# Regrouping the prompt blocks of a two-chain decoder step: blocks 0 and 1 in the first chain, blocks 2, 3 and the sample in the second

## The edit

The groups become `[0, 1]` and `[2, 3, SMP]`. Counts that were written for one block in the first chain are written with `FIRST`, the number of its blocks. Blocks 0 and 1 have their head norms and transposes ahead of the first chain; those of blocks 2, 3 and the sample stay beside it. Block 0's expert rows get new places in the second chain: the u rows up to the sample's memory values (mv 0), the v rows from mv 4 to router step 13. Block 1's top-16 results get 512 columns of their own.

```diff
-          ("r3", 2560), ("ring", 3 * 2048), ("s", 1104), ("toe", 2048), ("g", 1024), ("t", 4096)]
+          ("r3", 2560), ("ring", 3 * 2048), ("s", 1104), ("toe", 2048), ("g", 1024), ("t", 4096), ("tv", 512)]
...
-GROUPS = ([0], list(range(1, NB)))
+GROUPS = ([0, 1], [2, 3, SMP])
+FIRST = len(GROUPS[0])
...
-        U_PLACES = ([("mix", i) for i in (0, 2, 4, 5, 6)] + [("mq", i) for i in (0, 1, 2, 4, 5, 6)]
-                    + [("cross", b) for b in (1, 2, 2, 3, 4)])
-        V_PLACES = ([("mk", b) for b in (1, 3, 5, 7)] + [("mv", b) for b in (2, 5)] + [("mo", i) for i in (0, 2, 4, 6)]
-                    + [("router", x) for x in (0, 2, 4, 6, 8, 10)])
-        GELU_PLACE, TURN_PLACE = ("cross", 4), ("mk", 0)
+        U_PLACES = ([("mix", i) for i in (0, 1, 3, 4)] + [("mq", i) for i in (0, 1, 3, 4)] + [("cross", b) for b in (2, 3, 4)]
+                    + [("mk", b) for b in (0, 2, 4, 6)] + [("mv", 0)])
+        V_PLACES = ([("mv", b) for b in (4, 6)] + [("mo", i) for i in (0, 1, 3, 4)]
+                    + [("router", x) for x in (0, 1, 3, 4, 6, 7, 9, 10, 12, 13)])
+        GELU_PLACE, TURN_PLACE = ("mv", 1), ("mv", 3)
...
-            head_sqrt(0, 0, 1)
-            xt_block(N_MIX, 0)
-            head_sqrt(1, 1, NBLK)
+            for b in GROUPS[0]:
+                head_sqrt(b, b, b + 1)
+            for b in GROUPS[0]:
+                xt_block(TURN + b, b)
+            head_sqrt(FIRST, FIRST, NBLK)
...
-            head_norm(0, 0, 1, SQ)
+            for b in GROUPS[0]:
+                head_norm(b, b, b + 1, SQ)
...
-                    head_norm(1, 1, NBLK, SQ)
+                    head_norm(FIRST, FIRST, NBLK, SQ)
...
-            pe.wait_ge(s["mix_ready"], 1)
-            turn(N_MIX, mixed_pieces(0), ROWS[0])
+            for b in GROUPS[0]:
+                pe.wait_ge(s["mix_ready"], b + 1)
+                turn(TURN + b, mixed_pieces(b), ROWS[b])
...
                     pe.wait_ge(s["mkT_done"], 4)
-                    mixed_aside(1)
...
-                        pe.wait_ge(s["co_taken"], b + 1)
+                        pe.wait_ge(s["co_taken"], prompt[-1] + 1)
```

More of the change, by code:

```diff
@@ L372, in build @@
         TURN = 7
-        N_MIX = TURN
         N_EV = {}
-        n = TURN + 1
+        n = TURN + FIRST
         for g, blocks in enumerate(GROUPS):
@@ L429, in build @@
         JUNK = at("ring", 0, 1024)
-        TVF = [at("r2", 5120, NSUB * TOPK)] + [at("xtm", NSUB * TOPK * i, NSUB * TOPK) for i in range(NB - 1)]
-        TIFB = [at("r2", 5376, NSUB * TOPK)] + [at("xtm", 1024 + NSUB * TOPK * i, NSUB * TOPK) for i in range(NB - 1)]
+        TVF = ([at("r2", 5120, NSUB * TOPK), at("tv", 0, NSUB * TOPK)]
+               + [at("xtm", NSUB * TOPK * i, NSUB * TOPK) for i in range(NB - FIRST)])
+        TIFB = ([at("r2", 5376, NSUB * TOPK), at("tv", NSUB * TOPK, NSUB * TOPK)]
+                + [at("xtm", 1024 + NSUB * TOPK * i, NSUB * TOPK) for i in range(NB - FIRST)])
         TV = [x.rearrange("p (x k) -> p x k", x=NSUB) for x in TVF]
@@ L521, in _ @@
                 if kind == "mq1" and c0 == 0:
-                    sp.wait_ge(s["xn_ready"], TURN + 2)
+                    sp.wait_ge(s["xn_ready"], TURN + 2 * FIRST)
                     sp.dma_start(G, g_cross[0].partition_broadcast(P)).then_inc(s["gains_loaded"], 16)
                 if kind in ("mo0", "mo1") and c0 == 0:
-                    sp.wait_ge(s["xn_ready"], TURN + (1 if kind == "mo0" else 2 + len(GROUPS[1])))
+                    sp.wait_ge(s["xn_ready"], TURN + (FIRST if kind == "mo0" else 2 * FIRST + len(GROUPS[1])))
                     sp.dma_start(G, g_ffn[0].partition_broadcast(P)).then_inc(s["gains_loaded"], 16)
@@ L537, in _ @@
                 if kind == "pq0" and c0 == 0:
-                    sp.wait_ge(s["co_taken"], 1)
+                    sp.wait_ge(s["co_taken"], FIRST)
                     sp.dma_start(SKR, sub_keys[0].rearrange("h c k d -> k (h c) d")).then_inc(s["sk_loaded"], 16)
@@ L594, in gather @@
                 return pool.indirect_dma_start(slot, None, table[0], bass.IndirectOffsetOnAxis(idx.bitcast(U32), 0))
-            pool.wait_ge(s["mixed_turned"], NB - 1)
+            pool.wait_ge(s["mixed_turned"], NB - FIRST)
             pool.wait_ge(ns_stored[2], stored_through(2))
@@ L766, in mixed_copy @@
             def mixed_copy(b):
-                act.wait_ge(s["mixed_turned"], b)
+                act.wait_ge(s["mixed_turned"], b - FIRST + 1)
                 act.copy(XT[:, :, P * b:P * b + ROWS[b]],
                          PS[:, 6:8, :].rearrange("p a (k t) -> p (a k) t", k=4)[:, :, 0:ROWS[b]]).then_inc(s["mixed_done"], 1)
-            head_sqrt(0, 0, 1)
-            xt_block(N_MIX, 0)
-            head_sqrt(1, 1, NBLK)
+            for b in GROUPS[0]:
[3 more added lines that the diff above has]
+            head_sqrt(FIRST, FIRST, NBLK)
             junk = PS[:, 4:6, :].rearrange("p a c -> p (a c)")
@@ L819, in _ @@
                 sumsq(2 + 2 * g, h_rows(blocks), junk)
-                if g == 0:
-                    mixed_copy(1)
                 expert_step(g, ("turned keys", 0))
@@ L825, in _ @@
                 if g == 0:
-                    head_sqrt(2, SMP, NB)
+                    head_sqrt(FIRST + 1, SMP, NB)
                 for i, j in enumerate(j for j in range(len(JOBS)) if job_kind(j) == f"mq{g}"):
@@ L1364, in _ @@
                 if g == 0:
-                    head_norm(2, SMP, NB, (at("t", 1024, 512), at("t", 1536, 512)))
+                    head_norm(FIRST + 1, SMP, NB, (at("t", 1024, 512), at("t", 1536, 512)))
                 for i in range(2 * len(blocks)):
@@ L1758, in mixed_aside @@
                 pe.wait_ge(s["mix_ready"], b + 1)
-                if b >= 2:
-                    pe.wait_ge(s["mixed_done"], b - 1)
+                if b > FIRST:
+                    pe.wait_ge(s["mixed_done"], b - FIRST)
                 r = ROWS[b]
@@ L1796, in expert_step @@
                     expert_rows(0, V_PLACES.index(place))
-            xt_ready(N_MIX + 1)
+            xt_ready(TURN + FIRST)
             for g, blocks in enumerate(GROUPS):
@@ L1801, in _ @@
                 if g:
-                    pe.wait_ge(s["mixed_done"], NB - 1)
+                    pe.wait_ge(s["mixed_done"], NB - FIRST)
                 jobs(f"mix{g}")
@@ L1812, in _ @@
                     pe.wait_ge(s["mkT_done"], 4)
-                    mixed_aside(1)
                 for i, b in enumerate(blocks):
-                    pe.wait_ge(s["xn_ready"], TURN + (2 if g else 0) + i + 1)
+                    pe.wait_ge(s["xn_ready"], TURN + (2 * FIRST if g else 0) + i + 1)
                     turn(N_EV["cross", b], pieces(XN[i % 2], ROWS[b]), ROWS[b])
@@ L1914, in _ @@
                 for i, b in enumerate(blocks):
-                    pe.wait_ge(s["xn_ready"], TURN + (2 + len(blocks) if g else 1) + i + 1)
+                    pe.wait_ge(s["xn_ready"], TURN + (2 * FIRST if g else 0) + len(blocks) + i + 1)
                     turn(N_EV["ffn", b], pieces(QR[:, b, :], ROWS[b]), ROWS[b])
```

## What the kernel has to compute

```python
hp = hp + mix_output(ro, rg, do, lam_init, w_out[l])          # head norms, then @ w_out (1024 x 1024)
hp = hp + cross_attend(hp, g_cross[l], w_mq[l], w_mo[l], mk, mv)
hp = hp + peer_ffn(rms_norm(hp, g_ffn[l]), w_pq[l], sub_keys[l], peer_u[l], peer_v[l])
...
def peer_rows(xb, w_pq, sub_keys, peer_u, peer_v):
    q = (xb @ w_pq).reshape(n, PEER_HEADS, 2, PEER_DHALF)       # 8 heads, 2 halves of 128
    s = einsum('nhck,...', q, sub_keys)                         # 128 keys per half
    top_s, top_i = lax.top_k(s, 16)
    cand = top_s[:, :, 0, :, None] + top_s[:, :, 1, None, :]
    best_s, best_pos = lax.top_k(cand.reshape(n, 8, 256), 16)
    idx = ...                                                   # 128 experts of 16384 for each token
    g = softmax(best_s)
    a = gelu(einsum('nd,nhkd->nhk', xb, peer_u[idx]))
    return einsum('nhk,nhkd->nd', g * a, peer_v[idx])
```

## Where the time went without the edit

| what | value |
|---|---|
| time, median of 3 | 2325.94 us (2323.11 to 2328.35) |
| profiled execution | 2343.9 us, span 2341.9 us |
| TensorE (PE) busy | 1517.6 us (65%) |
| VectorE (DVE) busy | 1393.7 us (60%) |
| GpSimd (POOL) busy | 1213.6 us (52%) |
| ScalarE (ACT) busy | 199.0 us (8%) |
| DMA moved | 726.18 MB, mean 310 GB/s |

### One profiled run, no edit

How to read it: one execution, slowest core, us unless ns; L and a number is a source line. 1 busy time by engine, 2 the same in 40 slices (tenths; PEclk the granted TensorE clock), 3 DMA queues, 4 the chain that set the end, 5 groups by cost and what they waited for, 6 DMA issues and landing times.

```text
span 2341.9 us, 17442 instructions
## 1 busy us (share of the span) xinstructions
PE 1517.6 (65%) x6048; PEld 667.2 (28%) x6048; DVE 1393.7 (60%) x3124; ACT 199.0 (8%) x440; POOL 1213.6 (52%) x1126
## 2 busy tenths in 40 slices
PE   6999498987664925888991003994005999000998
PEld 3444243554632512233551001221001222000222
DVE  2878942361877776411589889965988304788000
ACT  3124200012001101001100000000000000100000
POOL 0311202100126866333344777777777776877774
PEclk9999698969876956799996556997557997555999
DMA  7786538564548988977774999999999999899998
GB/s 265 278 303 217 186 139 329 188 230 162 189 143 339 335 329 310 393 274 278 273 296 130 337 364 385 409 409 393 398 360 382 409 409 358 313 371 378 400 409 334
DMA packets 208423, 726.18 MB, mean 310 GB/s; under 512 B 20192, under 2 KB 25056, under 8 KB 197968
## 3 DMA queue, kind: packets, MB, share of 16 engines
q0 software_dynamic: 160368, 616.91, 69.3%
q1 hardware_dynamic: 39776, 99.22, 11.4%
q10 hardware_dynamic: 8192, 8.95, 1.1%
HBM read 714.96 MB, written 10.04 MB: 310 GB/s over the span
## 4 chain that ended last, share of the span: by engine, by line
PE 48%; POOL 25%; DVE 10%; issue 8%; DMA 6%; ACT 2%; SPq 0%; ACTq 0%; POOLq 0%; DVEq 0%
POOL arena L594 25%; PE ps L1787 20%; PE ps L1570 15%; PE ps L1947 3%; DVE arena L925 3%; DMA arena<-in_peer_v,arena 3%; DMA arena<-in_peer_u,arena 2%; DVE arena L1238 1%; DMA arena<-in_cache_diff_v,arena 1%; PE ps L1531 1%; PE ps L1965 1%; PE ps L1677 1%; PE ps L1853 1%; ACT ps L636 1%; PE ps L1743 1%
## 5 line engine op out<-in xcount | busy, mean ns | idle before, releaser
L594 POOL DMA_INDIRECT arena<-in_peer_u,arena x520 | 629.5, 1211 | 425.7 <-issue 153.3
L1238 DVE CUSTOM_DVE_ANT_0 arena<-arena 128x1024 f32<-128x1024 f32 x512 | 618.1, 1225 | 105.1 <-DMA arena<-in_peer_u,arena 95.5
L594 POOL DMA_INDIRECT arena<-in_peer_v,arena x520 | 495.2, 952 | 285.2 <-PE ps L1787 167.7
L1787 PE MATMUL ps<-arena 128*32 128x512 f32 x2048 | 589.0, 619 | 8.8 <-DMA arena<-in_peer_v,arena 7.0
L1570 PE MATMUL ps<-arena 128*128 128x512 f32 x960 | 434.3, 608 | 7.9 <-ACT arena L646 5.1
L1778 PE MATMUL ps<-arena 128*128 128x128 f32 x4 | 1.9, 474 | 541.6 <-DVE arena L925 541.6
L1787 PEld LDWEIGHTS ps<-arena 128*32 128x32 f32 x2048 | 166.3, 112 | 425.6 <-issue 307.7
L1570 PEld LDWEIGHTS ps<-arena 128*128 128x128 f32 x960 | 182.7, 194 | 238.1 <-issue 229.9
L925 DVE TENSOR_TENSOR arena<-arena,ps 128x512 f32<-128x512 f32 (+6 forms) x59 | 48.9, 830 | 291.6 <-PE ps L1787 165.8
L925 DVE TENSOR_TENSOR arena<-arena 128x256 f32<-128x256 f32 (+7 forms) x339 | 196.9, 608 | 21.1 <-DMA arena<-in_state_ret 6.7
L1778 PEld LDWEIGHTS ps<-arena 128*128 128x128 f32 x4 | 0.7, 182 | 544.6 <-DVE arena L925 544.6
(11 more groups left out here) (228 smaller groups left out, 1281.7 us busy)
## 6 DMA issues: line engine op xcount, KB each, us to landing
arena<-in_w_pq SPq DMA_DIRECT2D x8, 2048.0 KB, 15.2
arena<-in_w_in SPq DMA_DIRECT2D x7, 2048.0 KB, 10.8
arena<-in_peer_u,arena POOLq DMA_INDIRECT x520, 6.3
arena<-in_peer_v,arena POOLq DMA_INDIRECT x520, 8.8
arena<-in_w_out SPq DMA_DIRECT2D x4, 2048.0 KB, 8.6
arena<-in_w_mq SPq DMA_DIRECT2D x4, 2048.0 KB, 13.4
arena<-in_w_mo SPq DMA_DIRECT2D x4, 2048.0 KB, 14.0
arena<-in_cache_mem_k SPq DMA_DIRECT2D x8, 1024.0 KB, 8.0
```

The lines of the kernel that those rows point to most:

```text
L594: return pool.indirect_dma_start(slot, None, table[0], bass.IndirectOffsetOnAxis(idx.bitcast(U32), 0))
L1238: dve.tensor_tensor_reduce(row, row, QR[:, b, :], 1.0, 0.0, ALU.mult, ALU.add, DOTS[:, k:k + 1]).then_inc(s["u_used"], 1)
L1787: last = pe.matmul(PS[32 * j:32 * j + 32, 6 + half, :], window(n, i, j), row[:, 512 * half:512 * half + 512], start=(n == 0 and i == 0), s ...
```

## Measured

Run time went up by 2.0%.

The changed kernel takes 2381.65 us (median; 2362.46 to 2383.86) against 2327.14 us of the kernel before in the same set. The medians lie 54.5 us apart; the ratio over all runs is 1.020, 95% interval 1.012 to 1.028: slower, where 2300 us was forecast, though the interval leaves open whether by as much as 2%.

A forecast was written before the change was run, and what follows sets the result against it. The prediction took the second chain's early part as bound by the fetch of block 0's u rows. First chain +95 us and second chain -120 us gave -25 us, so 2300 us, 8 times in 10 between 2262 and 2342.

The forecast's parts named there:

- The first chain's growth: First chain: taking in block 1 lengthens it by about 95 us.
- Three projections: First chain: block 1's three projections cost TensorE 46 us in all.
- the router was put at 24 us: First chain's router: five more top-16 operations per sub-key cost some 24 us.
- the rest was put at 25 us: First chain: head norm, transposes and the further cross-attention step add an estimated 25 us.
- The second chain's reduction: Second chain: it becomes 120 us shorter once block 1 has left it.
- 84 MB a half: Second chain: each half moves some 84 MB, 240 us at about 350 GB/s; 480 us in all, less overlap, instead of 592.
- A gain of 25 us: Whole kernel: the stream behind the chains starts 25 us earlier, 95 us added less 120 us taken away.
- the early part: Second chain's early part: bound by fetching block 0's u rows at 343 GB/s; moving TensorE work out gains nothing by itself.
- the later part: Second chain's later part: time is free, with TensorE busy 111.4 of 112 us in the router, then 43 us at 117 GB/s.
- The new places: Second chain: u rows spread to the sample's memory keys put the sample's attention under the fetch; no separate size given.
- The other side: Second chain: nine slots make v rows wait on TensorE's steps, it shrinks only 75 us, time 2346 us; slower 0.20.

The follow-up runs named there:

- thin rows: Block 0's gathers after the first nine fetch 128 columns instead of 1024, dot products 128, matmuls 64; spans 2199.8 us (kernel before's grouping), 2246.1 us (changed kernel).

## Review

### Why the prediction was wrong

**The main cause.** Block 1's work was moved out of the stretch where it ran beside block 0's gathers, into a chain in which nothing can be gathered yet. With block 0's rows moved behind the chains, the regrouping makes the first chain 83.1 us longer and the second 86.7 us shorter. With the rows beside it, the second chain is only 49.3 us shorter (588.8 to 539.5), while the first grows by 84.6 us; the 35.3 us between them are the slowdown that the traces show, of 39.8 us between their spans. Put otherwise, the rows added 166 us to a bare second chain (without rows) of 423 us, and add 203 us to one of 336 us. Each bare length stands on one launch; the first projection of the second chain began within 4 us of the same time in the launches of one grouping.

**Why the rows take it back.** Here is what the second chain moves in either kernel, in one window each (the last three columns are the granted clock, the DMA share and GB/s), before and after:

```profile
671.00:1260.00 589.00, 435.88 (x1966) 213.58 (x1965) 343.05 (x916) 59.72 (x134) 300.64 (x264) 0.85 0.78 294
```

```profile
756.00:1295.00 539.00, 375.58 (x1765) 185.01 (x1763) 313.23 (x776) 45.62 (x112) 305.46 (x264) 0.81 0.86 322
```

The bytes are the same: 589 us at 294 GB/s and 539 us at 322 GB/s are both 173 MB, 264 gathers (247 of block 0, the first 17 of the next block), the weights and the sample's memory. At 409 GB/s, the most that the stream behind the chains holds over 100 us, they take some 424 us (an estimate from these rows). The old bare chain, 423 us, was as long as that; the new one, 336 us, is shorter than its own transfers, so what was taken out of it came out from beside a fetch that stayed. Both kernels stay far above those 424 us, so the bytes alone do not set their time. Fetching the rows whole but covering only 128 columns in the dot products and 64 in each matmul left 504 us of 540: delivery is the larger part of the 203 us, use some 35 us. With thin rows, an eighth of the bytes, and as cheap a use it was still 406 us, 70 us above the bare chain, and the chain of waits shows the gathers' issue and landing there.

Where the loss appears depends on where the rows are used. With block 0's rows at the places of the kernel before, as far as they exist, the projection behind the cross-attention (mo) with its norm, and the router, become shorter by all that they do without rows (15 and 23 us). The stretch ahead of mo becomes only 15 us shorter (361 to 346) in place of the 48.7 without rows; the same 176 gathers and 118 MB pass in it, at a DMA share of 0.90. With the new places that stretch is 53 us shorter, but ten groups of v rows in place of six are used in the router, and the rows lengthen it by 58 us where they lengthened it by 17. With thin rows at the new places the router is lengthened by 31 us already: more than half of the 58 us comes without the bytes, with the issue and the landing that groups wait for.

**The first chain's growth, forecast 95 us, was 84.6 us.** This term was right in kind and close in size. Three projections were put at 46 us and cost 39, the router was put at 24 us and became 28 us longer, the rest was put at 25 us and cost some 17, of which 7.5 us for the second head norm and its transposes ahead.

**The second chain's reduction, forecast 120 us, was 49.3 us.** This is the step that failed, and it failed twice. It was taken from bytes alone, 84 MB a half at about 350 GB/s, close to the 343 GB/s of the stretch where the u rows flowed; the chain moves 173 MB, and over its whole length the changed kernel reaches 322 GB/s. GpSimd stands idle there for 134 us until VectorE, and for 95 us until TensorE, has freed a row slot. And the term was not held against the work itself: even with no rows beside it the second chain becomes only 86.7 us shorter, which no more than pays for the first. A gain of 25 us would have needed the rows to hide better beside a chain that had less to hide them behind. The forecast's own reading, that the early part is bound by the fetch and that less TensorE work there gains nothing by itself, held in the main with the rows at the places of the kernel before (15 us gained); the later part, where it saw free time, has only 38 us of block 1's work in it.

**The new places, held to give overlap under the sample's attention, show no gain.** With the rows at the places of the kernel before, the new grouping takes 2379.67 us, ratio 1.0125 (1.0076 to 1.0175) to the kernel before; the second chain takes 536 us in place of 539. The router gets 40 us shorter and the stretch up to mo 38 us longer.

**The other side, named at 2346 us with the second chain shrinking by 75 us,** had the right direction, and the waits that it named, v rows and TensorE's steps waiting for each other, are seen in the changed router. Its size was still too small, and with the places of the kernel before the loss stands ahead of mo, where the u rows and the first v rows flow, and not in mo and the router.

**Still open.** Whether the number of slots, the issue of the gathers or the rate of the DMA engines sets the delivery wasn't separated: every kernel here has block 0's nine slots, and thin rows were not run at the early places.

### What to carry to other kernels

Work beside a prefetch is worth what the prefetch leaves uncovered: before moving it, compare the length of the remaining chain without the prefetch with what the prefetch needs alone. Here a move that is even by itself (83 us added, 87 us removed) cost 35 us, because it took cover away from a fetch that, but for nine gathers, starts only in that chain. To measure a chain's bare length, put the companion work behind it, with everything still computed; making the companion thin left its fixed costs in and gave 58 us in place of 87.

### What the runs showed of the hardware

A gather of 128 rows keeps GpSimd busy as long for rows of 512 B as for rows of 4 KB: in the new grouping, with the dot products cut to 128 columns and the matmuls to 64, 264 gathers took it 252.0 us when 247 of them fetched 512 B a row and 248.6 us when all fetched 4 KB. Beside VectorE's whole dot products it takes longer. With dot products and matmuls whole, the same 264 take 305.5 us, and nearly all of the difference lies in the u gathers, which run beside them. The groups of u gathers, first with dot products over 128 columns, then over 1024:

```profile
L596 POOL DMA_INDIRECT arena<-in_peer_u,arena x136 | 127.9, 940 | 186.2 <-DVE arena L1242 157.0 <-issue 25.9 <-PE ps L1793 3.2
...
L596 POOL DMA_INDIRECT arena<-in_peer_u,arena x136 | 181.7, 1336 | 165.7 <-DVE arena L1241 122.8 <-issue 37.8 <-PE ps L1791 5.1
```

From the start of its issue to its landing a thin gather took 2.49 us (512 B a row) where a group waited for it, of which 0.94 us on GpSimd. The Trainium skill's page "DMA: Bandwidth & Descriptors", section "Anatomy of one DMA — SWDGE (gpsimd) path", puts the fixed cost of such a transfer at about 2.0 us, to which the 2.49 us are near.

In the stream of v rows behind the chains the core moves 409 GB/s over 100 us at a DMA share of 1.03. The same page of the Trainium skill, section "Specifications", gives some 358 GB/s as the limit of HBM for one core, half of a stack's 716 GB/s; here, with one core at work, the measurement is above that half and decides.

```profile
1900.00:2000.00 100.00, 100.00 (x294) 29.35 (x293) 6.33 (x10) 4.31 (x10) 75.48 (x81) 0.96 1.03 409
```

The stream of the other blocks' rows, alike in all kernels with rows beside the second chain, took 1063 us in one run with thin rows and 1082 us in the other. Over the whole stream its 375 u gathers had a mean of 1131 ns in the one and 1176 ns in the other, some 17 us in all, about the difference; why they differ is not shown.
